# The four 32-row state updates of a step, issued together into four PSUM banks

**Profiler page.** The page is one execution under the profiler, slowest core; times in us unless marked ns, Lnnn a source line. Parts: engine busy times, 40 slices in busy tenths (PEclk is TensorE's granted clock), DMA queues, the critical chain, the costliest instruction groups (busy, mean ns, idle before and its releaser), DMA issues.

```text
span 1507.2 us, 27993 instructions; the slowest of 8 cores (1495.3 to 1507.2 us)
## 1 busy us (share of the span) xinstructions
PE 1407.2 (93%) x8392; PEld 654.0 (43%) x8392; DVE 740.8 (49%) x1472; ACT 665.6 (44%) x1283; POOL 411.3 (27%) x390
## 2 busy tenths in 40 slices
PE   4688699999999999999999999999987999799996
PEld 2344354444444444444444444444433445344452
DVE  2342522567665556665655773756751222124425
ACT  3445313556565555664656555566540111112112
POOL 3111001334343444443443533543440000000001
PEclk9899889999999999999999999999988999899998
DMA  9696015355766589666686874875787236725406
GB/s 181 147 200 111 17 70 105 112 182 176 181 204 184 150 227 240 184 189 179 176 202 192 234 183 146 220 212 177 226 210 165 85 91 149 176 84 199 157 25 204
DMA packets 135995, 246.90 MB, mean 164 GB/s; under 512 B 9099, under 2 KB 48907, under 8 KB 135834
## 3 DMA queue, kind: packets, MB, share of 16 engines
q1 hardware_dynamic: 95758, 205.70, 42.6%
q0 software_dynamic: 40096, 39.41, 18.2%
HBM read 191.11 MB, written 94.11 MB: 189 GB/s over the span
## 4 chain that ended last, share of the span: by engine, by line
PE 84%; DMA 6%; DVE 4%; issue 3%; ACT 2%; SPq 1%; POOL 1%; DVEq 0%; ACTq 0%; POOLq 0%
PE PJ L570 30%; PE PJ L586 7%; PE CU L630 4%; PE NUM L694 3%; PE CU L638 3%; PE CU L877 3%; PE PJ L877 3%; PE PJ L850 2%; PE NUM L850 2%; PE CU L850 2%; PE SN L877 2%; PE CU L802 1%; PE ST L675 1%; PE SN L714 1%; PE CU L570 1%
## 5 line engine op out<-in xcount | busy, mean ns | idle before, releaser
L570 PE MATMUL PJ<-ring,hnT 128*128 128x512 bf16 x2256 | 522.4, 379 | 2.6 <-ACT GE L961 2.6
L570 PEld LDWEIGHTS PJ<-ring,hnT 128*128 128x128 bf16 x2256 | 216.6, 98 | 250.0 <-issue 7.7
L1286 DVE SCALAR_TENSOR_TENSOR Css<-Css,decb,CU 128x512 f32<-128x512 f32 x256 | 180.0, 745 | 124.1 <-PE CU L638 124.1
L1276 DVE SCALAR_TENSOR_TENSOR Cst<-Cst,decb,CU 128x512 f32<-128x512 f32 x256 | 179.9, 744 | 114.0 <-PE CU L630 112.2
L1532 POOL TENSOR_SCALAR to<-to 128x512 f32<-128x512 f32 x64 | 95.4, 1491 | 303.6 <-ACT to L961 303.6
L1035 ACT ACTIVATE Cbf<-Cst,decb 128x512 bf16<-128x512 f32 x256 | 170.3, 714 | 7.8 <-DVE Cst L1274 5.4
L1077 ACT ACTIVATE GR<-zs,sm 128x512 f32<-128x512 f32 x64 | 46.2, 722 | 233.4 <-POOL sm L1539 233.4
L1515 POOL CAST Csb<-Css 128x2048 bf16<-128x2048 f32 x64 | 120.8, 1887 | 3.0 <-DMA Css<-sC 3.0
L586 PE MATMUL PJ<-hnT,ring 128*128 128x512 bf16 x512 | 113.8, 379 | 0.2 <-ACT qT L961 0.2
L1535 POOL TENSOR_TENSOR zs<-to,zs 128x512 f32<-128x512 f32 x64 | 81.4, 1272 | 43.1 <-ACT zs L961 43.1
L1506 POOL TENSOR_SCALAR rs<-ss 128x1 f32<-128x1 f32 (+1 forms) x34 | 6.6, 194 | 289.9 <-ACT sqy L1152 204.9
(11 more groups left out here) (298 smaller groups left out, 2062.9 us busy)
## 6 DMA issues: line engine op xcount, KB each, us to landing
Css<-sC SPq DMA_DIRECT2D x64, 1024.0 KB, 9.1
C_s<-Css SPq DMA_DIRECT2D x64, 1024.0 KB, 5.8
ring<-w_in POOLq DMA_DIRECT2D x28, 1024.0 KB, 14.0
yTs<-ysp SPq DMA_DIRECT2D x32, 512.0 KB, 6.1
xt<-xp SPq DMA_DIRECT2D x16, 512.0 KB, 7.8
ysp<-yTb SPq DMA_DIRECT2D x16, 512.0 KB, 4.0
ypS<-ypsp SPq DMA_DIRECT2D x32, 256.0 KB, 4.0
xr<-xp SPq DMA_DIRECT2D x16, 512.0 KB, 5.4
```

Of the source, the lines that this page charges most:

```text
L570: ins = e.matmul(out=b[:, :], lhsT=hnT[:, kc, c0:c1], rhs=w[:, kc, :], start=(kc == 0), stop=(kc == 7))
L1276: e.scalar_tensor_tensor(out=cst[:, dc, :], in0=cst[:, dc, :], scalar=decb[:, 4 * c + h:4 * c + h + 1], in1=CU[n % 2][:, :], op0=ALU.mult, ...
L1286: e.scalar_tensor_tensor(out=cst[:, r, :], in0=cst[:, r, :], scalar=decb[:, dcol:dcol + 1], in1=CU[n % 2][:, :], op0=ALU.mult, op1=ALU.add ...
```

**Timings so far.**

- time, median of 3: 1509.44 us (1508.78 to 1514.28)
- profiled execution: 1508.76 us, span 1507.2 us on the slowest core
- spans of the 8 cores: 1495.3 to 1507.2 us, clock 0.973 to 0.979
- busy over the span: TensorE 93%, VectorE 49%, ScalarE 44%, GpSimd 27%
- 734 to 757 us, two steps: TensorE 23.00 us, VectorE 16.50, ScalarE 14.55, GpSimd 11.31, of 23 us; granted clock 1.00
- 32-row updates, whole page: L638, 3% of the chain that ended last
- VectorE's reads of them: L1286, 256 times 745 ns, 180.0 us busy

**Computes.**

```python
def mlstm_chunk(carry, inp):
    C, n, m = carry
    ...
    num = jnp.einsum('bhts,bhsv->bhtv', s, v) + w_inter[..., None] * jnp.einsum('bhtd,bhdv->bhtv', q, C)
    den = jnp.sum(s, axis=-1) + w_inter * jnp.einsum('bhtd,bhd->bht', q, n)
    h = num / jnp.maximum(jnp.abs(den), jnp.exp(-m_t))[..., None]
    ...
    kw = k * w_state[..., None]
    C_new = decay[..., None, None] * C + jnp.einsum('bhsd,bhsv->bhdv', kw, v)
    ...

# per layer: hn = RMSNorm(x); proj = hn @ w_in -> a, z_a, q, k, v, o, z_m, gates
# prompt: 8 x (16 meta + 2048) tokens in chunks; sample: 128 sequences x 4 tokens, each with
# a state C of 4 heads x 512 x 512, read, used and written back
# y_mlstm = sigmoid(o) * layernorm(h) * silu(z_m)
```

**Patch.** The four matmuls of a step are issued one after the other, after the scores and the transpose of y and ahead of the z projection. They write NUM, a PJ bank (a new entry "su" in the list of PJ uses, between o and z), CU[0] and CU[1]. VectorE reads the four after it has masked the scores; it read two ahead of that before. The numerator waits for the read of NUM, and the counting of CU uses is renumbered, with three sample entries in a step in place of four.

```diff
@@ list of PJ uses
             pj(("o", h, c), "A", ("o", h))
+            pj(("su", h, c), "D")
             pj(("z", h, c), "A", ("z", h))
@@ counting
-            return 132 * h + 2 + 8 * c + dc - 2
-        return 132 * h + dc if c == 0 else 132 * h + 8 * c + dc
-    def cus_pos(h, c, dc):
-        return 132 * h + 8 * c - 4 + dc
+            return N_CU * h + 2 + 7 * c + dc - 2
+        return N_CU * h + dc if c == 0 else N_CU * h + 7 * c + dc
+    def cus_pos(h, c, r):
+        return N_CU * h + 7 * c - 3 + (0, None, 1, 2)[r]
@@ TensorE
-        def cu_bank(n):
-            if n >= 2:
-                e.wait_ge(dve_cu, n - 1)
-            return CU[n % 2]
+        def cu_bank(h, c, dc):
+            if dc >= 2:
+                e.wait_ge(dve_cu, cu_pos(h, c, dc - 2) + 1)
+            elif c > 0:
+                e.wait_ge(dve_cu, cus_pos(h, c, dc + 2) + 1)
+            elif h > 0:
+                e.wait_ge(dve_cu, cu_pos(h - 1, 16, dc + 2) + 1)
+            return CU[dc % 2]
-        def sample_update(h, c, r0):
+        def sample_update(h, c):
             e.wait_ge(act_vm, 4 * h + step_i(c) + 1)
+            if CH(h, c) > 1:
+                e.wait_ge(dve_yln, CH(h, c) - 1)
+            b1 = bank(("su", h, c))
+            e.wait_ge(dve_cu, cu_pos(h, c - 1, 3) + 1)
             d0 = 128 * step_dc(c)
-            for r in range(r0, r0 + 2):
-                b = cu_bank(cus_pos(h, c, r))
-                e.matmul(out=b[:, :], lhsT=kwE[32 * r:32 * r + 32, d0:d0 + 128], rhs=vm[step_i(c) % 2][32 * r:32 * r + 32, :], start=True, stop=True,
-                         tile_position=(32 * r, 0)).then_inc(pe_cu, 1)
+            for r in range(4):
+                ins = e.matmul(out=(NUM, b1, CU[0], CU[1])[r][:, :], lhsT=kwE[32 * r:32 * r + 32, d0:d0 + 128], rhs=vm[step_i(c) % 2][32 * r:32 * r + 32, :],
+                               start=True, stop=True, tile_position=(32 * r, 0))
+                ins.then_inc(pe_pj if r == 1 else pe_cu, 1)
@@ mlstm, ahead of the numerator
-            if CH(h, c) > 1:
-                e.wait_ge(dve_yln, CH(h, c) - 1)
+            e.wait_ge(dve_cu, cus_pos(h, c, 0) + 1)
@@ a step on TensorE
             tokens("o", h, c)
-            sample_update(h, c, 0)
             scores(h, c)
             if c > 1:
                 y_transpose(h, c - 1)
+            sample_update(h, c)
             tokens("z", h, c)
-            sample_update(h, c, 2)
             mlstm(h, c)
@@ VectorE
-        def sample_state(h, c, r0):
+        def sample_state(h, c):
             cst = Css[(CH(h, c) - 1) % NSC]
+            key = ("su", h, c)
             e.wait_ge(pool_cs, CH(h, c))
-            for r in range(r0, r0 + 2):
-                n = cus_pos(h, c, r)
-                e.wait_ge(pe_cu, n + 1)
+            for r in range(4):
+                if r == 1:
+                    e.wait_ge(pe_pj, pj_done(key))
+                else:
+                    e.wait_ge(pe_cu, cus_pos(h, c, r) + 1)
                 dcol = 4 * (17 + 4 * r + step_i(c)) + h
-                e.scalar_tensor_tensor(out=cst[:, r, :], in0=cst[:, r, :], scalar=decb[:, dcol:dcol + 1], in1=CU[n % 2][:, :],
-                                       op0=ALU.mult, op1=ALU.add).then_inc(dve_cu, 1)
+                e.scalar_tensor_tensor(out=cst[:, r, :], in0=cst[:, r, :], scalar=decb[:, dcol:dcol + 1], in1=(NUM, bank_of(key), CU[0], CU[1])[r][:, :],
+                                       op0=ALU.mult, op1=ALU.add).then_inc(dve_pj if r == 1 else dve_cu, 1)
@@ a step on VectorE
             chunk_state(h, c - 1, 2)
-            sample_state(h, c, 0)
             e.wait_ge(pe_S, CE(h, c))
             e.tensor_tensor(out=SWT[:, :], in0=ST[:, 0:128], in1=cfs("maskP"), op=ALU.mult).then_inc(dve_mask, 1)
-            sample_state(h, c, 2)
+            sample_state(h, c)
             e.wait_ge(pe_nd, CE(h, c))
```

More of the change, by code:

```diff
@@ L24 @@
 N_SET = 5
+N_CU = 116
 def place_of(s, t):
@@ L617, in columns @@
             ins.then_inc(pe_wcol, 1)
-        def cu_bank(n):
-            if n >= 2:
-                e.wait_ge(dve_cu, n - 1)
-            return CU[n % 2]
+        def cu_bank(h, c, dc):
[6 more added lines that the diff above has]
+            return CU[dc % 2]
         def chunk_update(h, c, dc0):
             for dc in range(dc0, dc0 + 2):
-                b = cu_bank(cu_pos(h, c, dc))
+                b = cu_bank(h, c, dc)
                 if c == 0:
@@ L907, in tensor_program @@
         e.wait_ge(act_pj, pj_free[P3_FIRST - 1][1])
-        e.wait_ge(dve_cu, 132 * NH)
+        e.wait_ge(dve_cu, N_CU * NH)
+        e.wait_ge(dve_pj, pj_read(("su", NH - 1, 16)))
         e.wait_ge(dve_ylnE, NH)
@@ L1273, in chunk_state @@
                 if c == 0:
-                    e.tensor_copy(out=cst[:, dc, :], in_=CU[n % 2][:, :]).then_inc(dve_cu, 1)
+                    e.tensor_copy(out=cst[:, dc, :], in_=CU[dc % 2][:, :]).then_inc(dve_cu, 1)
                 else:
-                    e.scalar_tensor_tensor(out=cst[:, dc, :], in0=cst[:, dc, :], scalar=decb[:, 4 * c + h:4 * c + h + 1], in1=CU[n % 2][:, :],
+                    e.scalar_tensor_tensor(out=cst[:, dc, :], in0=cst[:, dc, :], scalar=decb[:, 4 * c + h:4 * c + h + 1], in1=CU[dc % 2][:, :],
                                            op0=ALU.mult, op1=ALU.add).then_inc(dve_cu, 1)
-        def sample_state(h, c, r0):
+        def sample_state(h, c):
             cst = Css[(CH(h, c) - 1) % NSC]
+            key = ("su", h, c)
             e.wait_ge(pool_cs, CH(h, c))
-            for r in range(r0, r0 + 2):
-                n = cus_pos(h, c, r)
-                e.wait_ge(pe_cu, n + 1)
+            for r in range(4):
[3 more added lines that the diff above has]
+                    e.wait_ge(pe_cu, cus_pos(h, c, r) + 1)
                 dcol = 4 * (17 + 4 * r + step_i(c)) + h
-                e.scalar_tensor_tensor(out=cst[:, r, :], in0=cst[:, r, :], scalar=decb[:, dcol:dcol + 1], in1=CU[n % 2][:, :],
-                                       op0=ALU.mult, op1=ALU.add).then_inc(dve_cu, 1)
+                e.scalar_tensor_tensor(out=cst[:, r, :], in0=cst[:, r, :], scalar=decb[:, dcol:dcol + 1], in1=(NUM, bank_of(key), CU[0], CU[1])[r][:, :],
+                                       op0=ALU.mult, op1=ALU.add).then_inc(dve_pj if r == 1 else dve_cu, 1)
         def y_norm(h, c):
```

**Forecast.** TensorE was taken as the bound, then a loop through ScalarE's output gate read of 10.86 us a step; about 0.2 us saved in each of 64 steps, 13 us of the 27, gave 1497 us, range 1485 to 1507.

**Outcome.** Change in run time: +1.4%.

| | before | after |
|---|---|---|
| time, median | 1510.26 us (1508.78 to 1514.28) | 1531.85 us (1531.68 to 1533.19) |
| ratio | | 1.0141, 95% interval 1.012 to 1.0162: slower by 21.6 us |
| span of the profiled core | 1507.2 us | 1530.2 us |
| VectorE busy | 740.8 us | 807.6 us |
| a plain step (no query projection) | 11.04 us | 11.47 us |

The prediction was 1497 us, faster. The kernel became slower, above the whole range. The loss lies in the steps: from the state numerator of the first to that of the last it was 838.8 us before (274.93 to 1113.73) and 861.7 us after (275.90 to 1137.57).

What follows compares the result with a forecast made beforehand.

Steps and rivals of the forecast that it cites:

- The saving of 0.42 us a step: Sample updates on TensorE: if four matmuls last as long as two, 0.42 us a step, 27 us in 64 steps.
- The new wait: TensorE before z waits for ScalarE's output gate read; a loop of 10.86 us sets the step, against 10.62 of TensorE work.
- z to the state numerator: On TensorE, from z's start to the state numerator: 3.56 us, less 0.42 for the pair, 3.14.
- State numerator to the statistics: VectorE's statistics begin 0.35 us after the state numerator, where it was 0.67 because VectorE was evicting.
- Statistics to the end of the read: From VectorE's statistics to the end of ScalarE's output gate read: 7.29 us.
- Signal to TensorE's start: From the end of ScalarE's output gate read to z's start on TensorE: about 0.08 us.

**Why the prediction was wrong.**

**The outcome.** Merging the four updates was to take 0.42 us of TensorE work out of each of 64 steps, and the kernel became 21.6 us slower (1510.3 to 1531.9): a plain step went from 11.04 to 11.47 us, and one with query projections from 17.95 to 18.11 us, where 0.18 and 0.25 us less were forecast. Two things took back more than the merging gave. The first and larger is the order of the projection banks: the z projection came to need the bank of the output gate, whose read by ScalarE ends late. With that bank use taken out (one of the four matmuls left out), the kernel took 1498.9 us, 33 us less than after the change. With that bank use alone, the two pairs kept, it took 1555.0 us. The second is a collision of VectorE with GpSimd: a one-column operation went from 214 to 1278 ns, and the statistics of the numerator stand behind it. With that operation issued behind the statistics the complete kernel took 1515.1 us, 17 us less than after the change. With the bank use gone and both small operations of VectorE (one column and four) moved behind the statistics, it took 1479.3 us.

**The saving of 0.42 us a step: right as far as it was measured.** The four matmuls start within 0.01 us of each other. In the kernels where z waited for nothing, it started 0.33 us after the update, where the next work had started 0.32 us after a pair; they had three matmuls in place of four. With the causes below removed, again with three, a plain step was 10.62 us, exactly the 11.04 of before less 0.42. What four cost beside three was not measured: in the complete kernels z always waited, at best 0.56 us after the update's start.

**The new wait: right in kind.** The prediction said that z would wait for ScalarE's read of the output gate, and that a loop from z over the statistics and ScalarE back to z would set the step. It does; the profile shows 32.0 us of this wait, 64 times, where there was none. The sum along the loop, though, was 10.86 us against a measured 11.47. Term by term:

- z to the state numerator: 3.14 forecast, 3.12 measured.
- State numerator to the statistics: 0.35 forecast, 0.81 measured. This is the step of the prediction that failed. It held that VectorE, done earlier with its reads of the updates, would start the statistics earlier. It was done earlier (0.91 us ahead of the state numerator, where it had been 0.17 us behind), but just so its one-column operation fell on GpSimd's multiply and was held until its end: 751.42 + 1.28 = 752.70, the multiply 751.42 + 1.26 = 752.68. Before, the second pair's reads had kept VectorE busy until 749.61, the multiply ended at 749.89 and the one-column operation came at 749.98. With that operation moved away the term was 0.18.
- Statistics to the end of the read: 7.29 and 7.29.
- Signal to TensorE's start: 0.08 assumed, 0.25 measured (748.44 to 748.69). The prediction has no row for the 0.08.

The two errors are 0.46 + 0.17 = 0.63 us a step, less 0.02 in the first term: the 0.61 us that turn a saving of 0.18 into a loss of 0.43.

**The loop had a second way.** The prediction followed only the way over the statistics. With the one-column operation moved and the statistics early, the step went to 11.08 us and not below, for the read also stood behind two casts of ScalarE that wait for VectorE's state addition, and this for TensorE's chunk update (745.78 chunk update, 748.45 read). So even without the collision the bank order ate the gain: 1515.1 us against 1511.2 before, in the same series, ratio 1.0025. A smaller third way exists too. The transpose of the keys waits for their read, which stands behind the statistics; it cost 0.25 us a step (10.87 against 10.62) in the kernel without the bank use, in which the collision was still there.

**How sure the collision is.** The held operation ends with the multiply, and which one is held goes by what lies beside the multiply: without the bank use the 128x4 operation began 0.39 us after the multiply's start and was held to its end (0.91 us for 0.23), and the one-column one was quick (0.21). With both moved behind the statistics in the complete kernel, the statistics began 0.18 us after the state numerator's start. No run took the multiply itself away. This is what the Trainium skill's page "SBUF — State Buffer", section "Who interferes with whom", describes: a VectorE instruction with two SBUF inputs contends with a GpSimd instruction that reads SBUF, as does one in a 2-port mode, and the later one blocks for the whole of the other. The trace agrees: the one-column operation, both of whose tensor inputs lie in SBUF, lasted 1.28 us. Which mode the 128x4 one was in, no run here shows. The timeline of before already had the multiply from 748.62 to 749.89 and the two small operations at 749.84 and 749.98, so the danger of starting them earlier could have been read from it.

**What was not the cause.** State stores landed later (median 8.9 us, 5.8 before) and the DMA share rose, but with the bank use gone and the store still at 8.1 us the kernel took 1498.9 us, and with the small operations moved as well a plain step was TensorE's own 10.62 us with the store at 8.4 us. The granted clock did not change (0.973 to 0.979 before, 0.973 to 0.978 after).

**Why four banks.** The Trainium skill's page "TensorEngine Tiling (Array Packing)", section "Gotcha 1: PSUM Pressure", says that different row tiles write to different PSUM banks. This kernel keeps to that, and no run here tried it otherwise. It is the price of this merging: the fourth bank came from the pair that the projections alternate in. The complete kernel, with the output gate read ahead of the casts and both small operations behind the statistics, took 1493.4 us, 1.0% less than before. Its plain step is 10.84 us. The 0.22 us above 10.62 are the same bank: 0.26 us from the end of the gate's matmuls (estimated at 0.216 us each) to ScalarE's start, 0.60 of read and 0.25 back, 1.11 us in all, against 0.88 us of TensorE work between.

**What to carry to other kernels.**

An extra use of a bank in an alternating pair changes who waits for whom for all that come behind: write down, for each use, whose read it now needs and when that read ends, and follow that read back on its engine by every way, not by one. When work is moved, look at what the small operations of VectorE on SBUF will lie beside on GpSimd; a 0.2 us operation can last as long as the GpSimd one next to it, and it matters if a statistic stands behind it. Take the signal between engines from a row where one engine visibly waits for the other; for z it was 0.25 us and not 0.08.

**What the runs showed of the hardware that was not expected.**

- A 128x1 VectorE operation with both inputs in SBUF lasted 1278 ns (median of 64) and not 214 beside GpSimd's 128x512 multiply of 1.26 us, and ended with it; a 128x4 one with one tensor input lasted 0.91 us (median of 60, without the bank use) or 1.07 us (with the gate read first) and not 0.23. Where the 128x4 operation began 0.07 us ahead of the multiply (751.93 and 752.00, with the one-column operation moved), it kept its 0.23 us.
- From the end of ScalarE's read to the z projection that waited for it, it was 0.25 us after the change (748.44 to 748.69) and with the gate read first and the small operations moved (749.99 to 750.24). It is no constant: the transpose of the keys, where it waited for their read, started 0.14 us after the read's end (739.57 to 739.71, without the bank use).
- The list of waits understates: plain steps were 0.85 us longer than TensorE's work (11.47 against 10.62), but the profile gives 0.59 us of idle before z. From the update's start to z it was 0.99 us where 0.33 is enough, which is 0.66; part of it lies under the modelled end of the last matmul. Some 0.1 us more came before the transpose of the keys (3.58 us from the first of the sixteen projection matmuls, where it was 3.45 before the change), and another 0.1 before the update.
